# Block norms of a three-layer transformer step: squares moved from GpSimd to ScalarE and VectorE, normalised tiles made and split one by one

## What was changed

The squares of `h` behind up0's input are taken by ScalarE, in pairs of tiles that VectorE adds into `sums` and folds into `sumsq`. For in0 the last tile's square, and for up1 the last two, are added by TensorE itself. For up0, in0 and up1, VectorE multiplies each tile by gain and 1/rms, ScalarE adds the shift and rounds (high part), and VectorE makes the low part, one tile at a time; GpSimd's affine pass is gone. TensorE's first two chunks of up0, in0 and up1 run in `first_two`: for each tile of the contraction both chunks' products, and the last two tiles chunk by chunk. `u` with the shift, which one small product of in0 needs, is made by ScalarE afterwards. The small `glr` product and a group of modulation products of in0 stand behind both chunks.

```diff
@@ -546,42 +553,19 @@
                     a["w_ada"][0, k * P:(k + 1) * P, bass.ds(it * (RING * D // KD) + at, D)]
                 pool.dma_start(ada_raw[:, j % 2], src).then_inc(ada_landed[j % 2], 16)
-            def square_tile(k, first, last):
-                if first:
-                    link(nc.gpsimd.tensor_tensor(sumsq[:], h[:, k], h[:, k], ALU.mult))
-                    return
-                link(nc.gpsimd.tensor_tensor(sq[:], h[:, k], h[:, k], ALU.mult))
-                ins = nc.gpsimd.tensor_tensor(sumsq[:], sumsq[:], sq[:], ALU.add)
-                if last:
-                    ins.then_inc(summed, 1)
-                    norms[0] += 1
-                else:
-                    link(ins)
-            def sum_of_squares(ready, at, tiles, extra=None):
-                if norms[0]:
-                    pool.wait_ge(stat, norms[0])
+            def sum_of_squares_of_x():
                 for k in range(KD):
-                    if extra:
-                        extra(k)
-                    if k % tiles == 0:
@@ -643,6 +627,7 @@
             def mixer(m):
                 if m:
+                    pool.wait_ge(evacuated, 2 + UNIT[f"up{2 * m}"] + 1)
@@ -660,28 +645,13 @@
                 if m:
                     conv(m)
-            def affine(name, dst):
-                g, b = norm_gain(name)
-                i = STATS.index(name)
-                for kk in range(4):
-                    pool.wait_ge(scaled, 4 * i + kk + 1)
-                    for k in (2 * kk, 2 * kk + 1):
@@ -689,20 +659,10 @@
                     ada_load(4 + t, it)
             for t in range(2 * KD, KF):
                 ada_load(4 + t)
-            sums_over_units("down0", 1, lambda k: [ada_load(4 + KF + 2 * k + j) for j in range(2 if k < KD - 1 else 0)])
...
-                sums_over_units(f"down{2 * layer}", 1)
+            for j in range(2 * KD):
+                ada_load(4 + KF + j)
+            for layer in range(3):
                 mixer(layer)
-                sums_over_units(f"out{layer}", 2)
-                if layer == 1:
-                    sums_over_units("down3", 1)
@@ -732,10 +692,40 @@
                 w = T if i < 3 else T + TT
                 nc.scalar.activation(rstd[:, 0:w], ps_stat[:, 0:w], ACT.Sqrt, bias=eps[:], scale=1.0 / D).then_inc(rms, 1)
-            def norm(name):
+            def norm(name, between=None):
                 root_of_mean(name)
-                split_u(name, u_ready, 4 * STATS.index(name))
+                if between:
+                    between()
+                i = URGENT.index(name)
+                shift = norm_gain(name)[1]
+                for k in range(KD):
+                    act.wait_ge(scaled, KD * i + k + 1)
+                    nc.scalar.activation(uhi[:, k], u[:, k], ACT.Identity, bias=shift[:, k:k + 1]).then_inc(uhi_ready, 1)
+            def shift_u(name):
+                shift = norm_gain(name)[1]
+                act.wait_ge(ulo_ready, KD * SPLITS.index(name) + KD)
+                for k in range(KD):
+                    ins = nc.scalar.activation(u[:, k], u[:, k], ACT.Identity, bias=shift[:, k:k + 1])
+                ins.then_inc(u_ready, 1)
+            def square(name, m):
+                n = PAIRED.index(name)
+                if m % 2 == 0 and m:
+                    act.wait_ge(pair_added, 3 * n + m // 2)
+                nc.scalar.activation(sq_pair[:, m % 2], h[:, m], ACT.Square).then_inc(squared, 1)
+                if name == "final":
+                    nc.scalar.activation(sq_f[:, m % 2], h[:, m], ACT.Square,
+                                         scale=vec_a[:, A_FIN + m:A_FIN + m + 1]).then_inc(squared_f, 1)
+            def square_pair(name, t):
+                if t:
@@ -776,15 +766,18 @@
                 n0, e0 = seg(f"down{i}")
                 g = next_gain(f"down{i}")
-                def down(t, it=0):
-                    split_ahead(n0 + t, it)
-                    if t % 2 and g is not None:
-                        gained_hi(g, e0 + t // 2, t // 2, it, 2, 2)
-                with act.Fori(0, 2 * KD // RING - 1) as it:
-                    for t in range(RING):
-                        down(t, it)
-                for t in range(2 * KD - RING, 2 * KD):
+                name = {0: "in0", 1: "final", 2: "in1", 3: "up4", 4: "in2"}.get(i)
+                def down(t):
+                    split_ahead(n0 + t)
+                    if t % 2 and name:
+                        if g is not None:
+                            gained_hi(g, e0 + t // 2, t // 2)
+                        else:
+                            act.wait_ge(evacuated, 2 + e0 + t // 2 + 1)
+                        square(name, t // 2)
+                for t in range(2 * KD):
                     down(t)
             def att_exp(m, t):
@@ -907,6 +900,9 @@
                     if g is not None:
                         for k in (2 * t, 2 * t + 1):
                             gained_hi(g, e0 + t, k)
+                    else:
+                        act.wait_ge(evacuated, 2 + e0 + t + 1)
+                    square_pair(["up1", "up3", "up5"][m], t)
...
             act.wait_ge(early_direct, 1)
-            split_hi(0)
-            split_u("up0", u_ready, 0)
@@ -988,17 +982,60 @@
                                                in1=tiles_of(uhi, k, it, per).bitcast(F32),
                                                op0=ALU.mult, op1=ALU.subtract).then_inc(ulo_ready, 1)
-            def scale_u(name):
+            def root(name):
                 dve.wait_ge(rms, STATS.index(name) + 1)
                 link(nc.vector.reciprocal(rstd[:, 0:T], rstd[:, 0:T]))
-                for kk in range(4):
-                    s = slice(2 * kk, 2 * kk + 2)
-                    nc.vector.tensor_tensor(u[:, s], h[:, s], by_token(2), ALU.mult).then_inc(scaled, 1)
             def norm(name):
-                scale_u(name)
-                split_u(name)
+                g, b = norm_gain(name)
+                i, q = URGENT.index(name), SPLITS.index(name)
+                def low_part(k):
+                    dve.wait_ge(uhi_ready, KD * q + k + 1)
+                    nc.vector.scalar_tensor_tensor(out=ulo[:, k], in0=u[:, k], scalar=b[:, k:k + 1],
+                                                   in1=uhi[:, k].bitcast(F32), op0=ALU.add, op1=ALU.subtract
+                                                   ).then_inc(ulo_ready, 1)
+                for k in range(KD):
+                    nc.vector.scalar_tensor_tensor(out=u[:, k], in0=h[:, k], scalar=g[:, k:k + 1], in1=rstd[:, 0:T],
+                                                   op0=ALU.mult, op1=ALU.mult).then_inc(scaled, 1)
+                    if k:
+                        low_part(k - 1)
+                low_part(KD - 1)
+            def clear_sums(name):
+                n = PAIRED.index(name)
+                dve.wait_ge(stat, n + 1)
+                if name == "final":
+                    nc.vector.memset(sumsq_f, 0.0)
+                nc.vector.memset(sums, 0.0).then_inc(sum_clear, 1)
+                dve.wait_ge(sum_clear, n + 1)
+            def add_pair(name, count, p, it=0, signal=True):
+                n = PAIRED.index(name)
+                dve.wait_ge(squared, it * 2 + SQUARES[name] + count)
+                if p or not isinstance(it, int):
+                    dve.wait_ge(pair_added, it + 3 * n + p)
+                ins = nc.vector.tensor_tensor(sums, sums, sq_pair, ALU.add)
+                if name == "final":
+                    dve.wait_ge(squared_f, it * 2 + count)
+                    ins = nc.vector.tensor_tensor(sumsq_f, sumsq_f, sq_f, ALU.add)
+                if signal:
+                    ins.then_inc(pair_added, 1)
+                else:
+                    link(ins)
+            def fold():
+                return nc.vector.tensor_tensor(sumsq[:], sums[:, 0], sums[:, 1], ALU.add)
+            def sums_done(name):
+                if name == "final":
+                    link(nc.vector.tensor_tensor(sumsq_f[:, 0], sumsq_f[:, 0], sumsq_f[:, 1], ALU.add))
+                fold().then_inc(summed, 1)
@@ -1125,6 +1165,16 @@
                         split_ahead(n0 + t, it)
                         if i == 0:
                             ada_sum(2 + KF + t, it)
+                        if name and t % 4 == 3 and t < 2 * KD - 1:
+                            add_pair(name, m + 1, m // 2, it)
+                    if name == "in0" and t == 2 * KD - 2:
+                        link(fold())
+                        dve.wait_ge(squared, SQUARES[name] + KD - 1)
+                        nc.vector.tensor_tensor(sumsq[:], sumsq[:], sq_pair[:, 0], ALU.add).then_inc(summed, 1)
+                    elif name and name != "in0" and t == 2 * KD - 1:
+                        add_pair(name, KD, 3, signal=False)
+                        sums_done(name)
@@ -1299,9 +1349,6 @@
                     if m == 0 and s < KD:
                         ada_sum(5 * KD + 2 * s)
                         ada_sum(5 * KD + 2 * s + 1)
```

(124 more changed lines are left out.)

27 lines of the change are left out of this document (11 added, 16 removed).

## The program it belongs to

```python
def rmsnorm(x, g):
    return x * rsqrt(mean(x * x, axis=-1) + EPS) * g

# layer one, modulated; sh, sc, g1.. are parts of silu(c) @ w_ada + b_ada
u = rmsnorm(h, norm_ff1) * (1 + sc1) + sh1
h = h + 0.5 * g1 * (silu(u @ w_gate) * (u @ w_up)) @ w_down
u = rmsnorm(h, norm_mix) * (1 + sc2) + sh2
h = h + g2 * token_mixing(u)
u = rmsnorm(h, norm_ff2) * (1 + sc3) + sh3
h = h + 0.5 * g3 * (silu(u @ w_gate) * (u @ w_up)) @ w_down
x = rmsnorm(h, norm_final)
# layers two and three, the same shape without modulation
for l in (0, 1):
    x = x + 0.5 * ffn1(rmsnorm(x)); x = x + mix(rmsnorm(x)); x = x + 0.5 * ffn2(rmsnorm(x))
```

## Baseline

| | |
|---|---|
| time, median of 3 runs | 1788.34 us (1786.18 to 1790.19) |
| profiled execution, span | 1789.7 us |
| TensorE busy | 1704.9 us (95%) |
| VectorE busy | 1142.0 us (64%) |
| ScalarE busy | 775.7 us (43%) |
| GpSimd busy | 322.4 us (18%) |
| TensorE idle for the low part of `u` (L980) | 16.8 us, 4 times, longest 7.5 |
| TensorE idle for GpSimd's `sumsq` (L1546) | 8.9 us, 2 times, longest 4.9 |
| TensorE idle for `wlo` (L957) | 12.6 us, 24 times, longest 2.6 |

### One profiled run, no edit

One profiled execution on the slowest core, in us unless ns is written; L12 is line 12 of the kernel. 1 busy time (PEld: TensorE's weight loads), 2 busy tenths in 40 slices (PEclk: granted clock), 3 DMA queues, 4 the chain that ended last, 5 costly groups with the idle time before them and its releaser, 6 DMA issues.

```text
span 1789.7 us, 34039 instructions
## 1 busy us (share of the span) xinstructions
PE 1704.9 (95%) x13692; PEld 1651.5 (92%) x13692; DVE 1142.0 (64%) x1317; ACT 775.7 (43%) x862; POOL 322.4 (18%) x363
## 2 busy tenths in 40 slices
PE   6999979999699999999999899999999999899998
PEld 6899978999699999999998799999999988799998
DVE  5666777667545566666587676656665577666654
ACT  1443333354344434543473345444544464355441
POOL 3200353500400053000143130001000134130000
PEclk9999989999899999999999999999999999999999
DMA  8987987435556557654733256557765643256653
GB/s 304 270 266 238 285 294 240 160 107 175 143 162 179 149 169 188 188 166 130 221 122 116 72 165 187 166 161 191 195 181 146 203 154 109 72 144 186 179 162 104
DMA packets 496971, 315.51 MB, mean 176 GB/s; under 512 B 14015, under 2 KB 487850, under 8 KB 495978
## 3 DMA queue, kind: packets, MB, share of 16 engines
q1 hardware_dynamic: 487604, 282.34, 54.7%
q0 software_dynamic: 8288, 30.15, 4.6%
q10 hardware_dynamic: 982, 1.64, 0.3%
HBM read 313.04 MB, written 1.05 MB: 175 GB/s over the span
## 4 chain that ended last, share of the span: by engine, by line
PE 78%; DVE 11%; ACT 4%; issue 3%; POOL 2%; DMA 1%; DVEq 0%; ACTq 0%; POOLq 0%
PE bank L1489 23%; PE bank L1491 22%; PE bank L1490 22%; DVE wlo L957 4%; PE wide L1617 1%; DVE wlo L966 1%; ACT uhi L743 1%; PE bank L1533 1%; DVE h L1121 1%; DVE ulo L986 1%; PE bank L1517 1%; ACT whi L717 1%; POOL u L670 1%; DMA in_turn<-in_w_ada 1%; PE bank L1519 1%
## 5 line engine op out<-in xcount | busy, mean ns | idle before, releaser
L1489 PE MATMUL bank<-uhi,whi 128*128 128x256 f32 x2752 | 789.2, 287 | 26.7 <-DVE ulo L980 16.8
L1490 PE MATMUL bank<-ulo,whi 128*128 128x256 f32 x2752 | 783.5, 285 | 0.0
L1491 PE MATMUL bank<-uhi,wlo 128*128 128x256 f32 x2752 | 783.2, 285 | 0.0
L1489 PEld LDWEIGHTS bank<-uhi,whi 128*128 128x128 f32 x2752 | 532.8, 194 | 34.6 <-issue 22.4
L717 ACT CAST whi<-raw 128x2048 fp32r<-128x2048 f32 (+2 forms) x294 | 499.4, 1701 | 150.2 <-PE bank L1491 115.9
L1490 PEld LDWEIGHTS bank<-ulo,whi 128*128 128x128 f32 x2752 | 533.2, 194 | 0.3 <-issue 0.2
L1491 PEld LDWEIGHTS bank<-uhi,wlo 128*128 128x128 f32 x2752 | 533.0, 194 | 0.0
L957 DVE TENSOR_TENSOR wlo<-raw,whi 128x2048 fp32r<-128x2048 f32 (+2 forms) x248 | 505.6, 2049 | 4.4 <-ACT gat L891 3.1
L1489 PE MATMUL bank<-hhi,whi 128*128 128x256 f32 x1056 | 301.4, 285 | 9.0 <-DVE wlo L957 9.0
L1491 PE MATMUL bank<-hhi,wlo 128*128 128x256 f32 x1056 | 298.6, 283 | 0.0
L1490 PE MATMUL bank<-hlo,whi 128*128 128x256 f32 x1056 | 298.5, 283 | 0.0
(11 more groups left out here) (276 smaller groups left out, 1814.2 us busy)
## 6 DMA issues: line engine op xcount, KB each, us to landing
raw<-in_ffn_w_in SPq DMA_DIRECT2D x176, 512.0 KB, 4.9
in_turn<-in_w_ada POOLq DMA_DIRECT2D x56, 512.0 KB, 5.6
raw<-in_w_mix_in SPq DMA_DIRECT2D x52, 512.0 KB, 4.5
raw<-in_ffn_w_out SPq DMA_DIRECT2D x64, 384.0 KB, 3.2
raw<-in_w_ff_gate SPq DMA_DIRECT2D x44, 512.0 KB, 4.0
raw<-in_w_ff_up SPq DMA_DIRECT2D x44, 512.0 KB, 5.2
raw<-in_w_in SPq DMA_DIRECT2D x40, 512.0 KB, 4.7
raw<-in_ffn_w_out SPq DMA_DIRECT2D x64, 320.0 KB, 3.8
```

The costliest lines, as they stand in the source:

```text
L1489: mm(dst, wh, xh, start=first, stop=False)
L1490: mm(dst, wh, xl, start=False, stop=False)
L1491: return mm(dst, wl, xh, start=False, stop=last)
```

## Measured

New time over old: 0.9958, so close to no change.

The kernel with the change took 1779.3 us (median of 4 runs, 1777.69 to 1782.5), beside 1787.26 us for the kernel before on the same chip. The ratio is 0.9958, with a 95% interval of 0.9944 to 0.9972: about 7.5 us faster. The profiled execution spans 1780.7 us, against 1789.7 us before, so 9.0 us have to be found.

What follows compares the result with a forecast made beforehand. The prediction took TensorE (95% busy) to bound the kernel, with the change acting mostly where it idles. Its terms, 8 - 8.5 + 2 + 2.5 - 2 = 2 us faster, gave 1786.5 us, range 1780 to 1793.

Steps and rivals of the forecast that it cites:

- 8 us gained at the two later layer-one norms: Ahead of block one's mixer and its second feed-forward net: net gain 4 us at each, 8 together.
- 8.5 lost: Very first net: TensorE waits for both chunks before its first product, starts near 59 us instead of 50.73, losing 8.5 us.
- 2 returned at the very first net: Very first net: taking the early scaling pass (1.89 us for three of its four parts) off the chain returns 2 us.
- 2 lost ahead of the later mixers: Norms ahead of the two later mixers: they wait for VectorE's add and fold behind a weight split, 2 us lost.
- The failed step: Down projection where GpSimd took the final norm's squares: without them VectorE's low-part pass is shorter, 2.5 us back.
- a start 5.5 to 6 us earlier: Block one's mixer and second net: squares bypass GpSimd and tiles pass singly, so TensorE starts 5.5 to 6 us earlier.
- net gain 4 us at each: Same two places: the earlier start less what interleaving chunks 0 and 1 and the moved modulation products give back, 4 us each.
- a group of modulation products leaves the idle gap (1.7 us): Block one's mixer: these products no longer fill TensorE's idle gap, giving back 1.7 us of the earlier start.

## Review

### Why the prediction missed

The forecast was 1786.5 us (1780 to 1793), the sum of five terms: 8 us gained at the two later layer-one norms, 8.5 lost and 2 returned at the very first net, 2.5 gained over one down projection, 2 lost ahead of the later mixers. The measured time is 1779.3 us, just outside the range. The direction was right. The size wasn't, and two terms were off by much, in opposite directions. That the total still came near the range is luck. In what follows nets 0 to 5 are the six feed-forward nets in their order, two in each layer; the first mixer stands between nets 0 and 1.

**Main cause of the measured gain: GpSimd no longer works beside VectorE.** GpSimd's squares and adds had stretched VectorE's low-part passes, and those passes stand in TensorE's path in the down projections of nets 1, 3 and 4 and ahead of the up products of nets 3 and 5. There the change took 9.9 us and 5.6 us out. (Net 2's down projection fell by 2.0 us, but it varied by as much between kernels that don't differ there.) With GpSimd made to do unrelated work of the same kind in place of these squares in the changed kernel, 9.2 of the 9.9 us came back and nets 3 and 5 lost more than they had gained; the kernel took 1807.93 us. With ScalarE's loop alone written out in the old kernel, the rival cause, it took 1788.52 us (ratio 0.9988, 0.9975 to 1.0).

- **The failed step** is "VectorE's low-part pass took 2.16 us instead of 1.62; without them I expect 2.5 us back over that down projection". The mechanism was right. It was sized at half for the down projection of net 1 (5.1 us measured; a low part and the two weight splits behind it took 0.48 and 3.15 us instead of 0.79 and 4.11), and it was confined to the one stretch where the chain of waits showed a 2.16 us pass. In nets 3 and 4 the chain showed 1.62 us, because the pass that GpSimd stretched there was the shorter one ahead of it: the low part of `u`, 0.94 us instead of 0.48, on average over the 18 of that form 0.87 instead of 0.49. These small stretches were worth 4.9 us in nets 3 and 4, for which the forecast had nothing.
- **Nets 3 and 5** (2.8 us each) were in the forecast as unchanged. TensorE waits there for the last low parts. The wait fell from 3.1 to 1.8 us, and the clock did the rest. Before, the granted clock was 0.53 of full speed (the lower level, 1.2 GHz, for nearly all of it) from 1047.1 to 1049.6 us, right behind 3.1 us of idle time. After the 1.8 us it stayed at 1.00 (2.4 GHz), and the products up to the statistics took 3.7 us instead of 5.2. This second part isn't sure: in the old kernel with ScalarE's loop written out the same wait of 3.1 us was followed by 0.50 ahead of net 3 and by 1.00 ahead of net 5, and there net 5's up products took only 1.3 us longer than after the change.
- **The norms ahead of the first mixer and of the second net**: "a start 5.5 to 6 us earlier" was right, 6.0 and 5.8 us less pause. But "net gain 4 us at each" failed at the mixer, which then ran 8.4 us longer: 3.7 us of idle time, and 4.7 us of busy time at a mean granted clock of 0.94 instead of 0.97. The term was "a group of modulation products leaves the idle gap (1.7 us)", sized by what the products cost TensorE. They also hold VectorE, which stood idle for 10.37 us, from 271.2 to 281.6 us, for their sum, with weight splits and modulation sums queued behind. With the group alone moved ahead the kernel took 1775.48 us and the mixer 163.6 us instead of 167.8. With its two first chunks in order as well the mixer was back at 159.1 us, as long as before the change, and TensorE's idle time in it back at 4.4 us (8.3 us after the change, 4.6 before it). So the order of the products cost the mixer its time; how it divides between the group and the interleaving isn't shown, since the same mixer varied from 164.6 to 167.8 us with the clock in kernels that don't touch it. At the second net the start came 5.8 us earlier and the wait for chunk 2 was 1.7 us: 4.1 us of net gain, as forecast. The output products ahead of it ran 1.5 us longer, at a granted clock of 0.68 behind the same 2.9 us of idle time that left it at 1.00 before the change and with the group alone moved ahead. No edit explains that, and it left 2.6 us.
- **The very first net**: a start near 59 us less the 2 us returned, a net loss of 6.5 us, was right. TensorE started at 56.90 us, right behind the second chunk's low part, and the net's down products began 6.9 us late. With this net's chunks in order, the first product came at 48.55 us, 2.2 us ahead of the 50.73 us before the change, and the kernel took 1772.21 us.
- **The later mixers**: 2 us lost by the forecast, 1.5 us measured (the pauses ahead of them grew from 5.0 to 5.8 us each).

In sum the forecast had too little gain in the down and up projections (2.5 us forecast, 15.5 us measured in the places named above) and too much at the two norms (8 us gained by the forecast, 0.2 us measured, 1.5 us of the difference by the clock). The two errors cancelled in part.

The Trainium skill (SBUF — State Buffer, section "Who interferes with whom") says that a VectorE instruction with two inputs in SBUF contends with a GpSimd instruction that reads SBUF, and that one with at most one such input, outside the two-port modes, doesn't. The traces agree with it: beside GpSimd the low part of `u` (two SBUF inputs) took 0.94 us against 0.48 and the weight split 2.70 against 2.28, while the update of `h` from PSUM stayed at 0.68 us beside a GpSimd add. Not every such overlap stretched VectorE: a low part that began 0.13 us ahead of the add took 0.48 us, and the add was stretched instead. Had that sentence been applied to every stretch with squares in it, the failed term would have been larger.

The change holds a better kernel than it delivers, at a ratio of 0.9958: with the squares and the tile-by-tile norms kept, the group ahead and no interleaving, 1766.8 us (ratio 0.9858, 0.9828 to 0.9888).

### What to carry to other kernels

When work leaves GpSimd, look for the gain at every place where it ran beside VectorE, not only where the chain of waits shows a slow pass: a short pass stretched by up to 0.46 us ahead of the weight splits was worth about 2.4 us in each of two down projections, beside 5.1 us in the one where the chain showed it. When a product is moved behind others on TensorE, ask which engine waits for its result, and price that engine's queue and not only the product. Before a few microseconds in one stretch are put down to an edit, compare the granted clock there: 1.5 us came and went with it behind equal waits. Interleaving the first two chunks needs both chunks' operands ready and holds the first evacuation back; it showed a gain nowhere here, and moved the first product back by 8.3 us where the second chunk came late.

### What the runs showed of the hardware

- The stretching works on both sides. GpSimd's add of 128x256 took 0.72 to 0.74 us with nothing beside it, 2.0 us when it lay beside 1408-column splits alone and 2.65 to 2.67 us when it lay mostly beside a 2048-column split, in the kernel before and with the unrelated work alike.
- Equal waits of TensorE were followed by different clocks: 2.9 us by 1.00 and by 0.68, 3.1 us by 1.00 and by 0.50. The lower clock cost 1.5 us behind the 2.9 us wait in the kernel with the change, and about as much behind the 3.1 us wait in the kernel before.
- Written-out instructions on ScalarE began 0.2 us sooner than looped ones with a column taken from a register (idle ahead of the low part 0.92 and 0.71 us). Where GpSimd was busy this gave 0.6 to 0.7 us over a down projection of 65 us, and the splits behind it took 3.70 us for two instead of 3.15.
- With GpSimd idle the down projections of nets 1, 3 and 4 took 62.82, 62.99 and 62.82 us, the same as that of net 5 (62.82 us), which never had squares behind it: TensorE was busy for the whole of it.
